# Eight slots instead of six for the cache units of the sample group, two of them in a weight slot

**Trace summary.** How to read it: one execution, slowest core, us unless ns; L and a number is a source line. 1 busy time by engine, 2 the same in 40 slices (tenths; PEclk the granted TensorE clock), 3 DMA queues, 4 the chain that set the end, 5 groups by cost and what they waited for, 6 DMA issues and landing times.

```text
span 2804.4 us, 43515 instructions
## 1 busy us (share of the span) xinstructions
PE 2533.9 (90%) x13426; PEld 1963.6 (70%) x13426; DVE 936.3 (33%) x1905; ACT 528.9 (19%) x1336; POOL 653.6 (23%) x588
## 2 busy tenths in 40 slices
PE   4998789886899999999999978898689999999997
PEld 3887544454688888888888864444457887888886
DVE  3113465411232542233231245553112335222423
ACT  1012222212222111110000232222131221111100
POOL 0000022110132424443300001221211243444431
PEclk9999899878999999999999988996789999999999
DMA  6243344145122212221424233441522222222121
GB/s 195 68 123 102 94 121 123 57 138 173 44 87 90 91 60 91 91 72 62 150 80 134 78 109 97 122 118 55 175 91 90 91 75 77 91 85 75 54 90 45
DMA packets 288300, 270.92 MB, mean 97 GB/s; under 512 B 50883, under 2 KB 249747, under 8 KB 287811
## 3 DMA queue, kind: packets, MB, share of 16 engines
q1 hardware_dynamic: 271266, 258.43, 30.1%
q10 hardware_dynamic: 16800, 9.61, 1.1%
HBM read 258.36 MB, written 17.97 MB: 99 GB/s over the span
## 4 chain that ended last, share of the span: by engine, by line
PE 78%; SPq 8%; DVE 6%; issue 5%; ACT 1%; DMA 1%; POOL 0%; DVEq 0%; POOLq 0%; ACTq 0%
PE ps L1103 33%; PE ps L1229 9%; PE ps L630 6%; PE ps L705 5%; PE ps L706 5%; SPq L605 3%; PE ps L999 3%; PE ps L924 2%; PE ps L815 2%; SPq L602 2%; PE ps L863 1%; PE ps L664 1%; PE ps L663 1%; PE ps L712 1%; DVE arena L1899 1%
## 5 line engine op out<-in xcount | busy, mean ns | idle before, releaser
L1103 PE MATMUL ps<-hT,ring 128*128 128x260 f32 x1344 | 306.5, 385 | 5.6 <-DVE hT L1701 5.6
L1103 PEld LDWEIGHTS ps<-hT,ring 128*128 128x128 f32 x1344 | 257.4, 192 | 46.3 <-DVE hT L1701 6.5
L1587 POOL TENSOR_SCALAR ring<-ring,rr,gnat 128x31 f32<-128x31 f32 (+2 forms) x192 | 101.0, 535 | 547.2 <-DVE rr L1819 275.1
L1103 PE MATMUL ps<-hT,units 128*128 128x260 f32 x928 | 213.2, 382 | 0.0
L630 PE MATMUL ps<-cst,units 128*128 128x128 f32 x960 | 154.4, 292 | 51.2 <-DVE arena L1899 20.3
L1103 PEld LDWEIGHTS ps<-hT,units 128*128 128x128 f32 x928 | 176.3, 190 | 27.1
L705 PE MATMUL ps<-hT,ring 128*128 128x260 f32 x640 | 194.0, 385 | 0.0
L706 PE MATMUL ps<-hT,ring 128*128 128x260 f32 x640 | 193.5, 384 | 0.0
L630 PEld LDWEIGHTS ps<-cst,units 128*128 128x128 f32 x960 | 110.8, 148 | 91.9 <-DVE arena L1899 37.8
L1103 PE MATMUL ps<-arena,units 128*128 128x260 f32 x704 | 158.1, 383 | 0.4 <-DVE arena L2063 0.4
L1103 PEld LDWEIGHTS ps<-arena,units 128*128 128x128 f32 x704 | 133.6, 190 | 21.6 <-issue 1.2
(11 more groups left out here) (319 smaller groups left out, 4374.8 us busy)
## 6 DMA issues: line engine op xcount, KB each, us to landing
ring<-in_w_in SPq DMA_DIRECT2D x20, 2048.0 KB, 8.3
units<-in_cache_fox_kv SPq DMA_DIRECT2D x256, 128.0 KB, 2.2
units<-in_cache_sb_kv SPq DMA_DIRECT2D x256, 128.0 KB, 2.2
ring<-in_w_ffn_gate SPq DMA_DIRECT2D x22, 1024.0 KB, 5.3
ring<-in_w_ffn_up SPq DMA_DIRECT2D x22, 1024.0 KB, 7.9
ring<-in_w_ffn_down SPq DMA_DIRECT2D x16, 1408.0 KB, 6.2
units<-in_cache_nsa_cmp_kv SPq DMA_DIRECT2D x128, 128.0 KB, 2.6
units<-in_cache_nsa_sel_kv SPq DMA_DIRECT2D x256, 64.0 KB, 1.8
```

What stands on the lines that cost most here:

```text
L1103: last = mm(ps[:, bank, 0:H2], w[:, k, :], a[:, k, :], start=first and k == 0, stop=True, skip_group_check=True)
L1587: last = nc.gpsimd.tensor_scalar(p, p, one, gnat[:, i, c:c + 1], ALU.mult, ALU.mult)
```

**Timings so far.**

| | before |
|---|---|
| median of three runs | 2806.61 us (2799.85 to 2809.44) |
| the profiled execution, its time | 2806.2 us |
| the profiled execution, its span | 2804.4 us |
| granted TensorE clock, mean | 0.943 |
| TensorE matmul busy | 2533.9 us (90%) |
| weight load busy | 1963.6 us (70%) |
| VectorE / ScalarE / GpSimd busy | 936.3 / 528.9 / 653.6 us |
| share of the issuing queue (SPq) in the chain that ended last | 8% |

**Reference program.**

```
for l in range(2):
    h = rmsnorm(x)
    q, kv_cmp, kv_sel, kv_win, gates, qkv_b, qkv_c, logf, g_m = h @ w_in[l]      # split, rope, sigmoid
    o_a = g0*attend(compressed kv) + g1*attend(top-16 selected blocks) + g2*attend(window of 512)
    o_b = stick_breaking(q_b, k_b, v_b)
    o_c = forgetting_attention(q_c, k_c, v_c, cumsum(logf))
    u = g_m0*(o_a @ w_up_nsa) + g_m1*(o_b @ w_up_sb) + g_m2*(o_c @ w_up_fox)
    x = x + u @ w_out
    x = x + swiglu(rmsnorm(x), w_gate, w_up, w_down)
# for the sample, keys and values are [pages of the caches, the new token]
```

**Change tried.** The unit slots become eight. Slots 6 and 7 are the upper half of the ring's third slot. Their first units of a layer wait until the projection has read its last chunk, and are issued after the two chunks that used to stand between units 5 and 6. The first merge chunk, which overwrites that slot, waits for the sample's outputs in place of the prompt's last turned weights.

```diff
-USLOTS = 6
+USLOTS, OWN_SLOTS = 8, 6
...
-        units = sb("units", [P, USLOTS, 1024])
+        units = sb("units", [P, OWN_SLOTS, 1024])
...
+        def unit_slot(n):
+            i = n % USLOTS
+            return units[:, i, :] if i < OWN_SLOTS else ring[:, BEHIND % RING, 2048 + 1024 * (i - OWN_SLOTS):3072 + 1024 * (i - OWN_SLOTS)]
...
-            return units[:, n % USLOTS, :]
+            return unit_slot(n)
...
                 if n == BEHIND:
-                    sp.wait_ge(sems["pt_ps"], at(sp, "pt_ps", Layer(0), PER["pt_ps"]))
+                    sp.wait_ge(sems["so_ps"], at(sp, "so_ps", Layer(0), 1))
...
-                slot, sem = units[:, n % USLOTS, :], sems[f"u{n % USLOTS}"]
+                slot, sem = unit_slot(n), sems[f"u{n % USLOTS}"]
...
                 def free():
+                    if OWN_SLOTS <= n < USLOTS:
+                        sp.wait_ge(sems["proj_ps"], at(sp, "proj_ps", Layer(0), NT))
                     sp.wait_ge(sems[src[0]], at(sp, src[0], Layer(0 if m >= 0 else -1), src[1]))
...
-                for n in range(USLOTS):
+                for n in range(OWN_SLOTS):
                     load_unit(l, n)
                 for n in range(RING + 3, BEHIND):
                     load_chunk(l, n)
-                for n in range(USLOTS, NU):
+                for n in range(OWN_SLOTS, NU):
                     load_unit(l, n)
```

**Predicted.** The prediction took the one queue that issues all loads to bound the kernel where the change acts. 7 us (compressed) + 7 us (value) a layer, two layers, gave 2806.6 - 28 = 2779 us, between 2766 and 2793.

**After the run.** Change in run time: -1.3%.

The changed kernel takes 2772.65 us (median of five runs, 2762.04 to 2778.05) against 2806.86 us before (median of five), 34.2 us less: a ratio of 0.9869 (95% interval 0.9852 to 0.9887; the two medians alone give 0.9878). 2779 us was predicted.

The account below looks back on a forecast made before the run.

Parts of the forecast that it names:

- The queue's fixed price sets the pace, and what it issues in idle time is gained: Compressed and value parts: the issuing queue sets the pace, 4.5 us a compressed unit; two slots give a two-unit head start.
- TensorE's waits shrink by that in the value part: Value part: twelve issues go out in idle time, so TensorE's 17.1 us of waits shrink by about 7 us.
- 7 us of waits leave the compressed part: Compressed part: units 6 and 7 issue in idle time, 9 us ahead against 7.4 us of waits, taken as 7 us.
- The key part gains nothing: Key part, between compressed and value parts: it shows no such wait for units and gains nothing.
- The later merge chunk costs nothing: Merge load: held back without cost, as the up products run before the merge reads it; outputs end at 706.91.
- The sum: Whole kernel: 7 + 7 = 14 us a layer, 28 us over two layers.

**Why the forecast of 2779 us was nearly right, and where it fell short.**

The main cause of the 34.2 us is the head start of the issuing queue. With six slots the queue was the pacemaker in the compressed part and in the value part of each layer. Two more slots let it issue two units ahead of each part while it would otherwise stand idle. With the two compressed units held back until the moment at which six slots would have let them go, and eight slots afterwards, the kernel took 2795.66 us, 23.0 us more than the changed kernel; with the two value units held back in that way it took 2786.12 us, 13.5 us more. Together that is 36.5 us, all of the gain as far as these runs tell: the kernel before took 2.7 us more beside them than beside the changed kernel, so either difference may be that much too large. With every unit held to the rhythm of six slots nothing is left (2810.84 us, against 2809.54 us for the kernel before). The forecast had 28 us, 7 us in the compressed part and 7 us in the value part of each layer.

- *The queue's fixed price sets the pace, and what it issues in idle time is gained*: right for the value part. There the next two units, twelve issues, leave at 494.38 and 500.37, ahead of the first value product at 551.31. The last of TensorE's waits for a value unit ends 75.0 us after that product; before the change it ended 82.6 us after it. That is 7.6 us (8.4 us in the second layer), for the 7 us forecast from twelve issues. The value stage became 6.6 and 8.8 us shorter. The Trainium skill says in "DMA: Bandwidth & Descriptors", section "Anatomy of one DMA — SWDGE (gpsimd) path", that a wait on a semaphore happens on the issuing sequencer before the transfer is dispatched. The trace agrees: the next load needs a slot that TensorE has yet to read, and from 502.54 to 555.07 the queue issues nothing.
- *TensorE's waits shrink by that in the value part*: only half. The waits fell from 17.1 to 13.9 us in the first layer. The other half is busy time (70.47 to 67.14 us in the stage) at a granted clock of 0.78 in place of 0.75. With the two value units held back the same stage had less busy time than before the change, 67.85 us, but 21.2 us of waits, and took 93.36 us: in a stretch that the queue paces, time that TensorE saves can come back as waiting. So neither number alone measures the gain; the end of the last wait comes closer.
- *7 us of waits leave the compressed part*: this term was too small. All of the waits for compressed units went (7.4 and 7.1 us), and the stage became 10.3 and 11.8 us shorter. In the first layer 3.9 us of busy time went too, 59.35 to 55.44 us, and 1.1 us came back as waits for VectorE. The busy time is TensorE's clock: before the change a wait of 4.00 us was followed by a stretch at a granted clock of 0.50 (1.2 GHz), and the group of 64 products that takes 3.69 us at full clock took 5.53 us. After the change the stage is at 1.00 throughout. The timeline of TensorE (start us, us, what, count, idle time before and what ended it) and the stretch behind the wait (granted clock third from the end), before:

```profile
272.94 1.11 PE L630 MATMUL ps<-cst,units 128*128 128x128 f32 x4 [4.00 <-DMA units<-in_cache_nsa_cmp_kv]
273.98 5.53 PE L771 MATMUL ps<-arena,ring 128*64 128x127 f32 x64
...
272.94:276.50 3.56, 3.56 (x28) 3.23 (x30) 0.84 (x2) 0.77 (x2) 0.00 (x0) 0.50 0.47 147
```

  The timeline after:

```profile
263.72 0.65 PE L637 MATMUL ps<-cst,units 128*128 128x128 f32 x4 [0.23 <-DVE arena L1780]
264.30 3.69 PE L778 MATMUL ps<-arena,ring 128*64 128x127 f32 x64
```

  The Trainium skill ("TensorE: Matmul & The Clock Gate", section "Part 1: The HAM clock gate") describes the half rate as the default state, from which activity releases the array. The rows agree with it: 0.50 behind the wait of 4.00 us, 1.00 after the change, with 0.23 us of idle time ahead of the group.
- *The key part gains nothing*: this step failed. It became 3.1 and 3.7 us shorter, without a wait for a unit of its own before or after. With the two compressed units held back it was 210.9 us in both layers, though eight slots were in use behind them; with the two value units held back it was 207.0 and 206.9 us. So what it gained came out of the compressed part. It is busy time, 177.56 us before and 174.30 us after in the first layer for the same products, while idle time was 31.9 and 32.1 us. The view of stretches shows where: 10 to 40 us into the key part (the stretch; its length, then busy time and instruction count of TensorE, weight load, VectorE, ScalarE and GpSimd; the granted TensorE clock; DMA share; GB/s), before:

```profile
319.38:329.38 10.00, 8.14 (x34) 3.47 (x33) 3.76 (x11) 1.55 (x9) 0.77 (x2) 0.69 0.35 96
329.38:349.38 20.00, 16.24 (x87) 7.36 (x87) 10.54 (x25) 4.02 (x15) 4.04 (x8) 0.91 0.26 76
```

  and after:

```profile
303.98:313.98 10.00, 7.92 (x38) 3.83 (x38) 4.49 (x14) 1.54 (x9) 0.76 (x3) 0.76 0.36 104
313.98:333.98 20.00, 16.13 (x98) 7.52 (x97) 11.26 (x25) 5.27 (x18) 4.02 (x8) 1.00 0.36 105
```

  In the last 20 of these us the clock is 1.00 against 0.91, and 40 us into the key part TensorE is through 182 products in place of 168. The second layer has 180 and 168; there the clock of the first 20 us was lower after the change (0.59 and 0.56, against 0.68 and 0.67), that of the next 20 us higher (1.00 against 0.90). A second gap lies 80 to 100 us in: 1.00 and 0.99 after, 0.89 and 0.86 before. That the key part's clock goes with the compressed part is shown; what in the compressed part shifts it (the waits as such, or the moment at which the key part begins) is open.
- *The later merge chunk costs nothing*: right. It is issued at 683.26, right behind the sample's outputs at 683.00, and no product of the merge waits for its load. From the end of the outputs to the merge TensorE takes 61.4 us before and after, in both layers; 52.60 us of that run from the first up product on, against 52.39 us before. The kernel with every unit held to six slots and this chunk in its new place took 2810.84 us, against 2809.54 us.
- The sum was 28 us and the time fell by 34.2 us. Too little was counted for the compressed stage (3 to 5 us a layer) and for the key stage (3 to 4 us a layer). The stretches behind became a little longer: the one between keys and values by 1.0 us in both layers, at a granted clock of 0.70 in place of 0.72, and the one from the values to the merge by 2.3 us in the second layer, all of it ahead of the end of the sample's outputs. That this is part of the gain coming back is not shown: with every unit held to six slots, and so without a gain, these stretches were up to 1.0 and 2.6 us longer too.

**What to carry to other kernels.**

Where one queue issues many small loads at a fixed price and the consumer waits for it, as here, a slot more is worth the issue time of what goes out while the queue is idle. It is earned once per busy stretch, not once per load; the idle time ahead of the stretch is where to look. Look at the end of the last wait beside the sum of the waits, and add what each short wait costs in TensorE's clock behind it. That last part can stay as long as a late wait stays: with seven slots a wait of 3.36 us was left, the group behind it took 6.07 us in place of 3.69 us, and the kernel gained 15.4 us; with eight slots it gained 34.2 us.

**What the runs showed of the hardware that was not expected.**

Waits of 7.4 and 7.1 us in the compressed stage cost 10.3 and 11.8 us there, and 3.1 and 3.7 us more in the key stage, which had no such wait; with the two compressed units held back again, waits of 14.4 us over both layers came back, and the two stages took 74.4 and 210.9 us. TensorE's granted clock was 0.93 and 0.91 in the compressed stage with waits and 1.00 in both layers without them. In the key stage it was 0.94 in both layers behind a stage with waits, and 0.96 and 0.95 behind one without. The difference lies in two places, 20 to 40 us into the key stage (0.91 and 0.90, against 1.00 in both layers) and 80 to 100 us into it (0.89 and 0.86, against 1.00 and 0.99).
